# Low splits of the last block's projection moved from VectorE to GpSimd, with the convolution norm's means and sums placed inside the gate slices

## The chip, the cores and the metric

The kernel runs on one core of one Trainium2 chip. The metric is device microseconds of a whole execution; the median of three runs stands for a kernel. Engine names in the rows: PE is TensorE's matmul, PEld its weight load, DVE is VectorE, ACT is ScalarE, POOL is GpSimd, SP is SyncE.

## The reference, cut to what matters

Three blocks run one after the other on an activation of 512 tokens by 1024 channels, all in float32. The change lies in the third. Its first half is:

```python
h = rms_norm(x, pre_norm1[l]) * (1.0 + sc1) + sh1
proj = h @ w_in[l]                                # 1024 x 7168
u_glu, q, k, v, gate_logits = ...                 # 2048, 1024, 1024, 1024, 2048 columns
ua, ub = jnp.split(u_glu, 2, axis=-1)
u = ua * jax.nn.sigmoid(ub)
u = causal depthwise convolution of width 31 along the tokens, + conv_b[l]
u = jax.nn.silu(layer_norm(u, conv_ln_g[l], conv_ln_b[l]))
y_conv = u @ conv_w_out[l] + conv_b_out[l]
q1, q2, k1, k2 = rope(...)
att = causal_diff_attention(q1, q2, k1, k2, v, lam)
g_conv, g_att = jnp.split(jax.nn.sigmoid(gate_logits), N_BRANCH, axis=-1)
```

The layer norm takes its mean and its variance over the 1024 channels of a token.

## The kernel before, in words

**Layout.** Activations lie channels by tokens: a tile is 128 channels (partitions) by 512 tokens, and eight of them make 1024 channels. `A` is 48 such tiles, `W(i)` the i-th; `h` holds the projection's input; `ring` has four slots of 512 weight columns by 1024 rows. The eight PSUM banks hold a tile each; banks 0 to 3 take turns for projections, bank 4 and 5 serve rotations and norms.

**Three passes.** A float32 product is made of three reduced-precision matmuls. Each weight slice (128 columns of a granule by all 1024 rows, 128x1024 elements; for the values, two row blocks of 512 columns) is split: ScalarE writes its rounded high part to one of two slots (`split_high`, L457), then the low part, weight minus high, is written over the weight itself (`split_low`, L464). `three_passes` (L467 to L470) multiplies high by low input, high by high and low by high. A slice is 8 row blocks by three passes, 24 matmuls. The high slot of slice n+2 is free once TensorE has finished slice n; ScalarE waits for that, the low split for ScalarE, and TensorE (in `project_split`, L493) for the low split, through the semaphore `split_low`, counted over the whole kernel.

**The stage.** The projection of the last block (`in3_pe`, `in3_act`, `in3_dve`, L3154 to L3284) has 56 slices in this order: 16 for the gated unit (4 of `ub`, 4 of `ua`, twice), 8 of q, 8 of k, 8 of v, 8 of the attention gate (`ag`), 8 of the convolution gate (`cg`). The order of each engine's work is written out by hand; engines meet by semaphores alone.

- TensorE: the slices in order; during q and k, `rotate` (L3165) puts one rotation matmul into the next slice behind its second row block. Between the sixth and the seventh `cg` slice come the means of the convolution norm (`norm_mean`, L588: eight float32 matmuls against a constant matrix, summed in bank 5), once all channels are convolved. Behind the last slice come the eight sums of squares (`norm_sum`, L594, bank 4).
- ScalarE: before each tile's read a high split; it reads `ub` tiles through a sigmoid, copies q and k tiles (L3200) and v tiles, and reads gate tiles through a sigmoid (L3212, L3217). Then `norm_act`: eight squares (L614), with only two squares' buffers, so that the third waits for the first sum; the last two gate tiles (`last_two`); logarithm (L622) and exponential (L624) for the reciprocal root; eight silus (L648). ScalarE loads a function table where the function asks for another.
- VectorE: each low split of slices 2 to 55 (`split_next`, L3254), and between them what else it has: the product of `ua` and the gate (L3267), the convolution's 248 taps, the rotation's three operations per tile (L3274, L3277, L3278). A tap of channel tile c is one multiply-add of 128x512 elements: the first (L3245) starts the tile, the other 30 (L3247) add shifted copies, each waiting for the one before it. `conv(n)` issues the next n taps. After slice 55's split the remaining taps run out; then VectorE subtracts the mean (L664), and after ScalarE's root it scales (L672).
- GpSimd: nothing in blocks two and three.
- SyncE loads the weights, a granule of four slices (2 MB) at a time, into two ring slots.

**What follows.** `diff_pe` (L3300), the attention: its first scores (L3311) wait for all gate tiles to be read (`tile_read`) and for the norm's scaled tiles. ScalarE's first exponential of the attention is L3396, behind a table load (L3425).

Of the kernel before, what the change touches and what calls it, by code (L numbers as in the profile page):

```python
# [25 lines left out]
KD = D // P  # L26
# [217 lines left out]
def build(nc, w, out):  # L244
# [3 lines left out]
    with ctx:  # L248
# [170 lines left out]
        split_count, used_count = [0], [0]  # L419

        def number(slices):
            for i, s in enumerate(slices):
                s.q = split_count[0]
                s.before = slices[i - 2] if i >= 2 else None
                split_count[0] += 1
            return slices
# [32 lines left out]
        def split_low(eng, s, high, rhs=None, rhs_high=None, rhs_low=None):  # L459

            eng.wait_ge(sem("split_high"), s.q + 1)
            if rhs is not None:
                eng.tensor_tensor(parts(rhs_low(s.q % 2)), rhs, parts(rhs_high(s.q % 2)), ALU.subtract)
            eng.tensor_tensor(parts(s.raw()), s.raw(), parts(s.shaped(high(s.q % 2))), ALU.subtract)\  # L464
                .then_inc(sem("split_low"), 1)

# [5 lines left out]
        def project_begin(pe, slices, high, r_high, r_low, ready, first):  # L472

            for i, s in enumerate(slices):
                tile, w_high = s.g.first_tile + s.m, s.shaped(high(s.q % 2))
                pe.wait_ge(sem("split_low"), s.q + 1)
                bank_free(pe, tile)
                for k in range(s.g.kt):
                    if i == 0:
                        pe.wait_ge(*ready(k))  # L480
                    out = bank[tile % 4][:]
                    pe.matmul(out, parts(w_high[:, k, :]), parts(r_high(k)), start=(k == 0), stop=False)
                    pe.matmul(out, parts(s.raw()[:, k, :]), parts(r_high(k)), start=False, stop=False)
            for i, s in enumerate(slices):
                tile, w_high = s.g.first_tile + s.m, s.shaped(high(s.q % 2))
                for k in range(s.g.kt):
                    if i == 0:
                        first(k)
                    mm = pe.matmul(bank[tile % 4][:], parts(w_high[:, k, :]), parts(r_low(k)), start=False,
                                   stop=(k == s.g.kt - 1))  # L490
                mm.then_inc(sem("tile_ready"), 1)

        def project_split(pe, slices, high, r_high, r_low, first=None, between=None, behind=None):  # L493


            for i, s in enumerate(slices):
                g, tile = s.g, s.g.first_tile + s.m
                pe.wait_ge(sem("split_low"), s.q + 1)
                bank_free(pe, tile)
                w_high = s.shaped(high(s.q % 2))  # L500
                for k in range(g.kt):
                    if i == 0 and first:
                        first(k)
                    mm = three_passes(pe, bank[tile % 4][:], w_high[:, k, :], s.raw()[:, k, :], r_high(k), r_low(k),
                                      k == 0, k == g.kt - 1)
                    if k == 1 and between:
                        between()
                    if k == 5 and behind and i:
                        behind(i - 1)
                mm.then_inc(sem("tile_ready"), 1)  # L510

        def project_tokens_split(pe, slices, high, l_high, l_low, first):

            for i, s in enumerate(slices):
                g = s.g
                ends = s.k0 + 2 == g.kt
                pe.wait_ge(sem("split_low"), s.q + 1)
                for t in range(TT):
# [14 lines left out]
        def project_deep_split(pe, slices, high, r_high, r_low, start=True):  # L533

            for s in slices:
                g = s.g
                ends = g.tiles > 0 and s.k0 + 2 == g.kt
                pe.wait_ge(sem("split_low"), s.q + 1)
                for m in range(4):
# [313 lines left out]
        def in_pe(pe):  # L853
# [26 lines left out]
            for t in range(TT):  # L880
                tile, c = kv.first_tile + 2 + t, slice(t * P, (t + 1) * P)
                bank_free(pe, tile)
                for k in range(KD):
                    s = value_slices[k // 4]
                    pe.wait_ge(sem("split_low"), s.q + 1)
                    mm = three_passes(pe, bank[tile % 4][:, 0:256], in_x_high(k)[:, c], Hn(k)[:, c],
# [2251 lines left out]
        ag_slices, cg_slices = tile_slices(*L["ag3"]), tile_slices(*L["cg3"])  # L3138
        in3_slices = glu_slices + q_slices + k_slices + v3_slices + ag_slices + cg_slices
        for i, s in enumerate(in3_slices):  # L3140
            s.before = in3_slices[i - 2] if i >= 2 else None
# [12 lines left out]
        def in3_pe(pe):  # L3154
# [18 lines left out]
            project_split(pe, ag_slices, in3_high, in3_x_high, Hn)  # L3173
            project_split(pe, cg_slices[:6], in3_high, in3_x_high, Hn)
            norm_mean_pe(pe, lambda k: W(16 + k), ready=(seen("u_conved", KD),))
            project_split(pe, cg_slices[6:], in3_high, in3_x_high, Hn)
            norm_pe(pe, "conv_ln", None, conv_sq, mean=False)

        def in3_act(act):
# [43 lines left out]
            def last_two():  # L3223
# [3 lines left out]
            norm_act(act, "conv_ln", lambda k: W(16 + k), conv_sq, conv_r, eps,  # L3227
                     shift=lambda k: col("conv_ln_b_3", k), dst=lambda k: W(16 + k), func=ACT.Silu, between=last_two)

        TAPS = KD * CONV3  # L3230

        def in3_dve(dve):
# [20 lines left out]

            def split_next(n):  # L3254
                if n + 2 < len(in3_slices):
                    split_low(dve, in3_slices[n + 2], in3_high)

            for i in range(2):
                for m in range(4):
                    split_next(8 * i + m)  # L3260
                    if i:
                        conv(6)
                for m, tile in enumerate(tiles_of(*L[f"ua3{i}"])):
                    split_next(8 * i + 4 + m)
                    b = read_tile(dve, tile, m == 0)
# [3 lines left out]
            for n, tile in enumerate(rope_tiles):  # L3269
                raw, dst, t = W(14 + n % 2), W(24 + n), W(10 + n % 2)  # L3270
                split_next(16 + n)
                dve.wait_ge(sem("tile_read"), tile + 1)
                dve.wait_ge(sem("tables_in"), 32)
                step(dve.tensor_tensor(dst, raw, cos, ALU.mult))  # L3274
                conv(4)
                dve.wait_ge(*seen("rope_rotated", n + 1))
                step(dve.tensor_tensor(t, bank[4 + n % 2][:], sin, ALU.mult))  # L3277
                dve.tensor_tensor(dst, dst, t, ALU.add).then_inc(signal("roped"), 1)  # L3278
            for n in range(32, len(in3_slices)):
                split_next(n)  # L3280
                conv(6)
            conv(TAPS)
# [17 lines left out]
        def diff_pe(pe):  # L3300
            pe.wait_ge(sem("tile_read"), L["cg3"][-1].first_tile + 4)
            pe.wait_ge(*norm_at("conv_ln", "scaled", KD))

# [20 lines left out]
            def co_piece(n):  # L3324
# [3 lines left out]
                if k0 == 0:  # L3328
                    pe.wait_ge(sem("split_low"), s.q + 1)
                    pe.wait_ge(sem("tile_read"), tile)  # L3330
# [33 lines left out]
            scores(0)  # L3364
            scores(1)
            for u in range(len(dunits)):
                if u + 2 < len(dunits):
# [343 lines left out]
        vector_program = (block1_dve, block2_dve, block3_dve)  # L3711
        pool_program = (block1_pool,)
        block = ctx.enter_context(nc.Block())
# [132 lines left out]
```

## Time and profile before

| | us |
|---|---|
| median of three runs | 3140.04 |
| lowest and highest run | 3139.59, 3140.21 |
| span of the profiled execution, first to last instruction | 3138.8 |
| TensorE busy | 2872.8 |
| VectorE busy | 1638.2 |
| ScalarE busy | 1005.9 |
| GpSimd busy | 18.7 |
| slices of the projection on TensorE, about | 2177 to 2513 |
| first scores of the attention | 2531.48 |

The profile is that of one execution; its own time is given by its span, 3138.8 us, and what the measurement adds around it is the difference to the runs' times. All times in rows are microseconds from the span's start, unless they are means (ns). A row of a timeline gives start, duration, engine and line, the operation with output and inputs, and in brackets the idle time before it with the one that ended it. A row of groups gives busy time and mean duration, then the idle time of the engine just before the group's instructions. Matmul ends are modelled, so matmuls that follow each other are given as longer than the interval between their starts.

### The profile page before, as it was taken

Reading aid. Unit: us, or ns where it says so; the run is one execution under the profiler, and the core shown is the slowest. Engines: PE = TensorE matmul, PEld = TensorE weight load, DVE = VectorE, ACT = ScalarE, POOL = GpSimd, SP = SyncE. Lnnn points to the kernel's source line nnn. Section 1 sums busy time; section 2 is a strip of 40 time slices with the busy share of each in tenths; the row PEclk is TensorE's granted clock in tenths of the full one; section 3 lists DMA queues with packets and bytes.
Section 4 is the critical chain, followed back from the end, with each engine's and each line's share of the span. In section 5 each row is a group of like instructions: output and inputs, shape, how many; then the busy total and the mean of one; then the engine's idle time right before and its main releaser. Section 6 shows DMA issues by size and latency. Waiting matters only on the chain.

```text
span 3138.8 us, 37053 instructions
## 1 busy us (share of the span) xinstructions
PE 2872.8 (92%) x15172; PEld 2039.9 (65%) x15172; DVE 1638.2 (52%) x2659; ACT 1005.9 (32%) x1600; POOL 18.7 (1%) x36
## 2 busy tenths in 40 slices
PE   6997888998888899999998999998999978799999
PEld 4875755334343588775576788885867745568886
DVE  6676764332232553339343454545999868343444
ACT  3326233110100333624423222334222266333343
POOL 0000000000000000000000000000000000000000
PEclk9998989999999999999999999998999989999999
DMA  8431004899999522210321354510322200223220
GB/s 290 177 118 55 3 3 169 357 427 427 427 428 428 194 102 81 81 54 28 108 81 56 126 209 166 208 48 26 114 81 81 81 27 28 89 99 107 81 81 27
DMA packets 138178, 452.99 MB, mean 144 GB/s; under 512 B 7216, under 2 KB 10928, under 8 KB 125488
## 3 DMA queue, kind: packets, MB, share of 16 engines
q1 hardware_dynamic: 129968, 434.38, 36.4%
q10 hardware_dynamic: 5760, 8.14, 0.7%
q0 software_dynamic: 2304, 8.39, 0.7%
q8 instruction: 108, 1.77, 0.2%
q14 instruction: 38, 0.31, 0.0%
HBM read 446.70 MB, written 4.19 MB: 144 GB/s over the span
## 4 chain that ended last, share of the span: by engine, by line
PE 71%; DVE 13%; DMA 10%; ACT 3%; issue 2%; SPq 1%; DVEq 0%; ACTq 0%
PE bank L468 17%; PE bank L469 16%; PE bank L470 16%; DMA A<-in_expert_w 9%; PE bank L2022 4%; PE bank L2611 3%; DVE A L3247 2%; PE bank L594 2%; DVE ring_parts L464 1%; PE bank L1402 1%; PE bank L2042 1%; DMA ring<-in_w_ada 1%; PE bank L588 1%; PE bank L3165 1%; DVE small L3476 1%
## 5 line engine op out<-in xcount | busy, mean ns | idle before, releaser
L470 PE MATMUL bank<-A_parts,ring_parts 128*128 128x512 f32 (+1 forms) x1024 | 400.3, 391 | 0.0
L464 DVE TENSOR_TENSOR ring_parts<-ring,A_parts 128x1024 fp32r<-128x1024 f32 x198 | 241.6, 1223 | 271.4 <-ACT A_parts L457 271.2
L457 ACT ACTIVATE A_parts<-ring 128x1024 fp32r<-128x1024 f32 x198 | 208.1, 1054 | 503.2 <-PE bank L470 452.4
L468 PE MATMUL bank<-A_parts 128*128 128x512 f32 x744 | 295.6, 397 | 4.0 <-DVE ring_parts L464 3.8
L469 PE MATMUL bank<-A_parts 128*128 128x512 f32 (+2 forms) x752 | 289.8, 385 | 0.0
L468 PE MATMUL bank<-h_parts,A_parts 128*128 128x512 f32 (+1 forms) x720 | 281.9, 391 | 2.9 <-DVE h_parts L2478 2.3
L469 PE MATMUL bank<-h_parts,A_parts 128*128 128x512 f32 x680 | 265.6, 391 | 0.0
L470 PE MATMUL bank<-h_parts,ring_parts 128*128 128x512 f32 x664 | 259.6, 391 | 0.0
L2022 PE MATMUL bank<-ring,A 128*64 128x512 f32 (+1 forms) x960 | 219.0, 594 | 35.2 <-DMA ring<-in_expert_w 23.4
L470 PEld LDWEIGHTS bank<-A_parts,ring_parts 128*128 128x128 f32 (+1 forms) x1024 | 192.4, 188 | 41.5
L469 PE MATMUL bank<-ring_parts 128*128 128x512 f32 x528 | 207.3, 393 | 0.0
L457 ACT ACTIVATE ring_parts<-ring 128x1024 fp32r<-128x1024 f32 x88 | 93.2, 1061 | 318.8 <-PE bank L470 307.0
L470 PE MATMUL bank<-ring_parts 128*128 128x512 f32 x464 | 182.4, 393 | 0.0
L2022 PEld LDWEIGHTS bank<-ring,A 128*64 128x64 f32 (+1 forms) x960 | 72.4, 126 | 167.6 <-issue 166.2
L3247 DVE SCALAR_TENSOR_TENSOR A<-A,vecs 128x511 f32<-128x511 f32 (+14 forms) x240 | 176.4, 735 | 7.4
L468 PE MATMUL bank<-h_parts,ring_parts 128*128 128x512 f32 x432 | 176.5, 409 | 0.8 <-DVE ring_parts L464 0.6
L468 PEld LDWEIGHTS bank<-A_parts 128*128 128x128 f32 x744 | 140.1, 188 | 36.5 <-DVE ring_parts L464 5.0
L464 DVE TENSOR_TENSOR ring_parts<-ring,ring_parts 128x1024 fp32r<-128x1024 f32 x88 | 107.6, 1224 | 107.8 <-ACT ring_parts L457 106.7
L469 PEld LDWEIGHTS bank<-A_parts 128*128 128x128 f32 (+1 forms) x752 | 140.9, 187 | 30.4 <-issue 1.9
L468 PEld LDWEIGHTS bank<-h_parts,A_parts 128*128 128x128 f32 (+1 forms) x720 | 134.8, 187 | 33.0 <-issue 2.9
L469 PEld LDWEIGHTS bank<-h_parts,A_parts 128*128 128x128 f32 x680 | 128.3, 189 | 26.7 <-issue 0.5
L470 PEld LDWEIGHTS bank<-h_parts,ring_parts 128*128 128x128 f32 x664 | 125.2, 189 | 26.5
(594 smaller groups left out, 5041.8 us busy)
## 6 DMA issues: line engine op xcount, KB each, us to landing
ring<-in_expert_w SPq DMA_DIRECT2D x62, 2048.0 KB, 18.1
ring<-in_w_in SPq DMA_DIRECT2D x37, 2048.0 KB, 8.3
A<-in_expert_w SPq DMA_DIRECT2D x33, 2048.0 KB, 21.3
ring<-in_w_ada SPq DMA_DIRECT2D x24, 2048.0 KB, 12.5
ring<-in_w_ff SPq DMA_DIRECT2D x16, 2048.0 KB, 8.0
ring<-in_w_ffn_gate SPq DMA_DIRECT2D x5, 2048.0 KB, 7.9
ring<-in_w_ffn_up SPq DMA_DIRECT2D x5, 2048.0 KB, 7.8
ring<-in_w_o SPq DMA_DIRECT2D x4, 2048.0 KB, 8.0
```

The source lines that it names most:

```text
L457: act.activation(parts(s.shaped(high(s.q % 2))), s.raw(), ACT.Copy).then_inc(sem("split_high"), 1)
L464: eng.tensor_tensor(parts(s.raw()), s.raw(), parts(s.shaped(high(s.q % 2))), ALU.subtract)\
L468: pe.matmul(out, parts(w_high), parts(r_low), start=start, stop=False)
L469: pe.matmul(out, parts(w_high), parts(r_high), start=False, stop=False)
L470: return pe.matmul(out, parts(w_low), parts(r_high), start=False, stop=stop)
L588: mm = pe.matmul(bank[5][:], sq("mean"), src(k), start=(k == 0), stop=(k == KD - 1))
L594: pe.matmul(bank[4][:], sq("mean"), squares(k % 2), start=(k == 0), stop=(k == KD - 1)).then_inc(sem("norm_summed"), 1)
L1402: mm = pe.matmul(dst[o, at64(j)], s(a)[o, at64(j)], moving, start=True, stop=True)
L2022: mm = pe.matmul(bank[4 + j][own_, :], rows_t[:, k * P + own_.start:k * P + own_.stop], weights(s, j)[:, k * T:(k + 1) * T], start=(k == 0 ...
L2042: mm = pe.matmul(bank[h_][own_, :], hid_t[:, f * P + own_.start:f * P + own_.stop], wt[s][:, f, h_ * T:(h_ + 1) * T], start=(f == 0), stop ...
L2611: mm = pe.matmul(bank[tile % 4][:], ring_tile(g)[:, k, m * P:(m + 1) * P], rhs(k), start=(k == 0), stop=(k == KD - 1))
L3247: ins = dve.scalar_tensor_tensor(y[:, i:T], u[:, 0:T - i], tap, y[:, i:T], ALU.mult, ALU.add)
```

## The change

- The low splits of slices 4 to 55 are issued by GpSimd, in a loop of its own (`block3_pool`), with a semaphore of their own, `pool_low`; each waits for its high split. VectorE keeps those of slices 0 to 3, and issues slices 2 and 3 ahead of its loop. Every slice carries the semaphore and count on which TensorE waits for it (`s.low`).
- VectorE's loop holds gate products, rotations and taps alone; the rotation's tiles take five taps each instead of four, and what is left of the 248 runs in one piece behind them.
- The means of the convolution norm are put one by one inside `cg` slices 1 to 4 (positions `CONV_MEAN_AT`, slice and row block), each waiting for its own channel tile; the first also waits for all rotations, which use bank 5.
- The sums of squares are put behind the row blocks of the seventh `cg` slice, one each.
- ScalarE reads the last two gate tiles behind the norm's silus instead of ahead of its root.
- The attention's first two units of scores wait for the norm's root to have begun and for the centred tiles; the wait for all gate tiles stands behind them.

```diff
         def number(slices):
             for i, s in enumerate(slices):
+                lows["split_low"] += 1
+                s.low = ("split_low", lows["split_low"])
...
             eng.tensor_tensor(parts(s.raw()), s.raw(), parts(s.shaped(high(s.q % 2))), ALU.subtract)\
-                .then_inc(sem("split_low"), 1)
+                .then_inc(sem(s.low[0]), 1)
...
-                pe.wait_ge(sem("split_low"), s.q + 1)
+                pe.wait_ge(sem(s.low[0]), s.low[1])
...
                     if k == 5 and behind and i:
                         behind(i - 1)
+                    if among:
+                        among(i, k)
...
+        lows["split_low"] -= len(in3_slices) - 4
+        for i, s in enumerate(in3_slices[4:]):
+            s.low = ("pool_low", i + 1)
...
-            project_split(pe, cg_slices[:6], in3_high, in3_x_high, Hn)
-            norm_mean_pe(pe, lambda k: W(16 + k), ready=(seen("u_conved", KD),))
-            project_split(pe, cg_slices[6:], in3_high, in3_x_high, Hn)
-            norm_pe(pe, "conv_ln", None, conv_sq, mean=False)
+
+            def conv_mean(c):
+                if c == 0:
+                    pe.wait_ge(*seen("roped", 2 * KD))
+                pe.wait_ge(*seen("u_conved", c + 1))
+                norm_mean(pe, c, lambda k: W(16 + k))
+
+            def conv_sums(i, k):
+                if (i, k) in CONV_MEAN_AT:
+                    conv_mean(CONV_MEAN_AT.index((i, k)))
+                if i == 6:
+                    norm_sum(pe, "conv_ln", k, conv_sq)
+
+            project_split(pe, cg_slices, in3_high, in3_x_high, Hn, among=conv_sums)
+
+        CONV_MEAN_AT = ((0, 3), (0, 6), (1, 3), (1, 6), (2, 3), (2, 6), (3, 2), (3, 5))
...
             norm_act(act, "conv_ln", lambda k: W(16 + k), conv_sq, conv_r, eps,
-                     shift=lambda k: col("conv_ln_b_3", k), dst=lambda k: W(16 + k), func=ACT.Silu, between=last_two)
+                     shift=lambda k: col("conv_ln_b_3", k), dst=lambda k: W(16 + k), func=ACT.Silu)
+            last_two()
...
-            def split_next(n):
-                if n + 2 < len(in3_slices):
-                    split_low(dve, in3_slices[n + 2], in3_high)
-
+            for s in in3_slices[2:4]:
+                split_low(dve, s, in3_high)
             for i in range(2):
                 for m in range(4):
-                    split_next(8 * i + m)
                     if i:
                         conv(6)
                 for m, tile in enumerate(tiles_of(*L[f"ua3{i}"])):
-                    split_next(8 * i + 4 + m)
...
-                split_next(16 + n)
...
-                conv(4)
+                conv(5)
...
-            for n in range(32, len(in3_slices)):
-                split_next(n)
-                conv(6)
             conv(TAPS)
...
         def diff_pe(pe):
-            pe.wait_ge(sem("tile_read"), L["cg3"][-1].first_tile + 4)
-            pe.wait_ge(*norm_at("conv_ln", "scaled", KD))
+            pe.wait_ge(*norm_at("conv_ln", "std", 1))
+            pe.wait_ge(*norm_at("conv_ln", "centered", KD))
...
             scores(0)
             scores(1)
+            pe.wait_ge(sem("tile_read"), L["cg3"][-1].first_tile + 4)
...
-        pool_program = (block1_pool,)
+        def block3_pool(pool):
+            for s in in3_slices[4:]:
+                split_low(pool, s, in3_high)
+
+        pool_program = (block1_pool, block3_pool)
```

## Rows read from the trace of the kernel before

**Rows 1.** The page's head and its line of busy times.

```profile
span 3138.8 us, 37053 instructions
...
PE 2872.8 (92%) x15172; PEld 2039.9 (65%) x15172; DVE 1638.2 (52%) x2659; ACT 1005.9 (32%) x1600; POOL 18.7 (1%) x36
```

**Rows 2.** Windows: busy us (x operations) by engine, PE clock, DMA share.

```profile
2268.00:2379.00 111.00, 105.25 (x416) 76.56 (x415) 99.86 (x132) 24.26 (x33) 0.00 (x0) 1.00 0.24 84
2379.00:2443.00 64.00, 64.00 (x285) 52.97 (x284) 60.83 (x78) 19.07 (x24) 0.00 (x0) 1.00 0.24 82
...
2514.00:2534.00 20.00, 7.97 (x23) 2.94 (x21) 6.97 (x16) 18.03 (x26) 0.00 (x0) 0.74 0.31 105
```

**Rows 3.** Groups of VectorE, 2204 to 2494: busy, mean | idle before.

```profile
L3247 DVE SCALAR_TENSOR_TENSOR A<-A,vecs 128x511 f32<-128x511 f32 (+14 forms) x240 | 176.4, 735 | 7.4
L464 DVE TENSOR_TENSOR ring_parts<-ring,ring_parts 128x1024 fp32r<-128x1024 f32 x48 | 58.8, 1224 | 13.9 <-ACT ring_parts L457 12.9
L3278 DVE TENSOR_TENSOR A<-A 128x512 f32<-128x512 f32 x16 | 11.1, 692 | 0.5
L3277 DVE TENSOR_TENSOR A<-bank,A 128x512 f32<-128x512 f32 x16 | 11.1, 691 | 0.5
L3274 DVE TENSOR_TENSOR A<-A 128x512 f32<-128x512 f32 x16 | 10.9, 683 | 0.0
L3267 DVE TENSOR_TENSOR A<-bank,A 128x512 f32<-128x512 f32 x8 | 5.5, 683 | 0.0
L3245 DVE TENSOR_SCALAR A<-A,vecs 128x512 f32<-128x512 f32 x8 | 4.3, 543 | 0.1
```

**Rows 4.** Timeline of VectorE: start us, duration us, line.

```profile
2204.35 0.68 DVE L3267 TENSOR_TENSOR A<-bank,A 128x512 f32<-128x512 f32 x1
...
2488.50 1.23 DVE L464 TENSOR_TENSOR ring_parts<-ring,ring_parts 128x1024 fp32r<-128x1024 f32 x1
2489.64 4.51 DVE L3247 SCALAR_TENSOR_TENSOR A<-A,vecs 128x487 f32<-128x487 f32 x6
```

**Rows 5.** Timeline of ScalarE: rotations, gates, norm.

```profile
2274.28 1.06 ACT L457 ACTIVATE ring_parts<-ring 128x1024 fp32r<-128x1024 f32 x1 [5.34 <-PE bank L470]
...
2281.17 1.06 ACT L457 ACTIVATE ring_parts<-ring 128x1024 fp32r<-128x1024 f32 x1 [5.34 <-PE bank L470]
...
2438.66 1.06 ACT L457 ACTIVATE ring_parts<-ring 128x1024 fp32r<-128x1024 f32 x1 [3.89 <-PE bank L470]
...
2444.10 1.06 ACT L457 ACTIVATE ring_parts<-ring 128x1024 fp32r<-128x1024 f32 x1 [3.90 <-PE bank L470]
...
2495.59 1.06 ACT L457 ACTIVATE ring_parts<-ring 128x1024 fp32r<-128x1024 f32 x1 [4.18 <-PE bank L470]
...
2497.15 1.28 ACT L630 ACT_TABLE_LOAD   x1
...
2521.99 1.28 ACT L622 ACT_TABLE_LOAD   x1
...
2523.99 1.28 ACT L624 ACT_TABLE_LOAD   x1
...
2527.22 5.01 ACT L648 ACTIVATE A<-A,vecs 128x512 f32<-128x512 f32 x8
...
2533.57 0.37 ACT L3396 ACTIVATE h<-bank,small 128x128 f32<-128x128 f32 x1
```

**Rows 6.** Groups of TensorE, 2495 to 2534: the sums, the means.

```profile
L594 PE MATMUL bank<-ring,square 128*128 128x512 f32 x16 | 7.6, 612 | 0.0
L588 PE MATMUL bank<-A,square 128*128 128x512 f32 x16 | 7.0, 592 | 0.0
```

**Rows 7.** Groups of GpSimd over the whole span.

```profile
L1982 POOL COPY A<-A 128x1 uint32 x16 | 2.9, 181 | 940.6 <-POOLq L1979 557.3 <-PE bank L2010 383.3
```

**Rows 8.** Timeline of ScalarE in the norm before the stage.

```profile
2146.09 0.69 ACT L622 ACTIVATE A<-bank,small 128x512 f32<-128x512 f32 x1 [1.22 <-PE bank L594]
2146.81 0.63 ACT L624 ACTIVATE A<-A 128x512 f32<-128x512 f32 x1
```

More of the change, by code:

```diff
@@ L419, in build @@
         split_count, used_count = [0], [0]
+        lows = {"split_low": 0}
         def number(slices):
             for i, s in enumerate(slices):
+                lows["split_low"] += 1
+                s.low = ("split_low", lows["split_low"])
                 s.q = split_count[0]
@@ L491, in project_begin, with project_split @@
                 mm.then_inc(sem("tile_ready"), 1)
-        def project_split(pe, slices, high, r_high, r_low, first=None, between=None, behind=None):
+        def project_split(pe, slices, high, r_high, r_low, first=None, between=None, behind=None, among=None):
             for i, s in enumerate(slices):
                 g, tile = s.g, s.g.first_tile + s.m
-                pe.wait_ge(sem("split_low"), s.q + 1)
+                pe.wait_ge(sem(s.low[0]), s.low[1])
                 bank_free(pe, tile)
@@ L516, in project_tokens_split @@
                 ends = s.k0 + 2 == g.kt
-                pe.wait_ge(sem("split_low"), s.q + 1)
+                pe.wait_ge(sem(s.low[0]), s.low[1])
                 for t in range(TT):
@@ L537, in project_deep_split @@
                 ends = g.tiles > 0 and s.k0 + 2 == g.kt
-                pe.wait_ge(sem("split_low"), s.q + 1)
+                pe.wait_ge(sem(s.low[0]), s.low[1])
                 for m in range(4):
@@ L884, in in_pe @@
                     s = value_slices[k // 4]
-                    pe.wait_ge(sem("split_low"), s.q + 1)
+                    pe.wait_ge(sem(s.low[0]), s.low[1])
                     mm = three_passes(pe, bank[tile % 4][:, 0:256], in_x_high(k)[:, c], Hn(k)[:, c],
@@ L3328, in co_piece @@
                 if k0 == 0:
-                    pe.wait_ge(sem("split_low"), s.q + 1)
+                    pe.wait_ge(sem(s.low[0]), s.low[1])
                     pe.wait_ge(sem("tile_read"), tile)
```

## The prediction

> **What bounds the kernel now.** I read the page first. GpSimd works 18.7 of 3138.8 us [rows 1], so the change hands work to an engine that is idle for the whole of the last block. Then I cut the stage into stretches [rows 2]. TensorE is at 100% of its clock and busy 105.25 of 111 us while q and k are rotated, and 64.00 of 64.00 us over the values and the first gates; VectorE is busy 99.86 of 111 and 60.83 of 64 beside it. So two engines are nearly full, TensorE by a little more. From 2514 to 2534 us it turns round: TensorE works 7.97 of 20 us at a granted clock of 0.74 (between its two levels of 1.2 and 2.4 GHz), ScalarE 18.03. That is the convolution norm standing alone between the projection and the attention. A stage of 330 us with TensorE full leaves little to win in its body; the bubble behind it, and the lag of VectorE in its last slices, are what can be had.
>
> The DVE groups of the stretch [rows 3] say what VectorE does: 240 taps at 735 ns, 8 first taps, 16 rotations of three operations, 8 gate products, and 48 low splits at 1224 ns. The DVE timeline [rows 4] shows how they stand: a split of 1.23 us, then six taps from 2489.64, with no idle time. The ACT rows [rows 5] give TensorE's pace, because each high split starts 0.2 us after TensorE lets go of a slice: 2438.66 to 2444.10 is one slice, 5.44 us; the nine intervals from 2444.10 to 2495.59 take 51.49 instead of 48.96.
>
> **The change, part by part.**
>
> *Splits leave VectorE.* TensorE gets back the 51.49 - 48.96 = 2.5 us in which its slices waited behind taps. In the rest of the stage the intervals are 5.44 already, or 6.89 in the rotations (2274.28 to 2281.17), where the copy on ScalarE sets the pace; nothing is won there.
>
> *Splits on GpSimd.* 52 of them, of duration p. The trace has no elementwise GpSimd operation but a copy of one column, 181 ns [rows 7]. From below p is the VectorE split's 1.22 us [rows 3]. From above I take what TensorE can stand: a slice of 5.44 less the 0.2 to release and ScalarE's 1.1 us leaves 4.1 us; beyond it every second slice waits for the excess, as there are two slots. The ends are a factor 3.4 apart and no row is near GpSimd's speed, so I take their geometric middle, 2.2 us. By itself such a split costs TensorE nothing: 0.2 + 1.1 + 2.2 = 3.5 of 5.44. If that cover goes, above 4.1, the excess counts some 18 times (36 slices outside the rotations, half of them). The Trainium skill (GPSIMD Engine Reference, Elementwise — side-by-side cycle accounting) times a two-input operation on 2048 elements at 4497 ns against 2293 for VectorE; an estimate by that page for 1024 is 2.25 us. No run here shows it.
>
> *What a GpSimd split costs VectorE.* The ends are nothing, and all of p (VectorE stands still while GpSimd reads). Of VectorE's 304 remaining operations in the stretch, 272 (240 taps and 32 rope products) take both operands from the same memory that GpSimd reads; 24 read a bank and 8 have one operand [rows 3]. So nearly nothing would be spared if the two exclude each other, and nothing at all is paid if they don't. I take the upper end, on judgement: no row of before has the two beside each other. The Trainium skill (SBUF — State Buffer, Who interferes with whom) says that a VectorE instruction with two inputs there and a GpSimd instruction that reads there block each other, the second "fully blocks". By that rule the sum is the one below, and without it the first rival; no run here shows it yet.
>
> *VectorE's end by that.* Without splits its work from 2204.35 is 176.4 + 11.1 + 11.1 + 10.9 + 5.5 + 4.3 = 219.3 us plus 8.4 of gaps [rows 3], 227.7. Until the taps end GpSimd makes some 47 splits (VectorE makes that many now): 47 x 2.24 = 105.3. About 6 of those lie beside operations that read a bank (16.6 us of them, at GpSimd's share of a third) or beside VectorE's own waits. Taps end at 2204.4 + 227.7 + 105.3 - 6 = 2531.4. Now they end at 2489.64 + 4.51, about 2494.1 [rows 4]. That is 37.3 us later.
>
> *Means in gate slices 1 to 4.* The last waits for all taps at k=5 of the fourth slice. TensorE stands there, and behind that wait everything else on its queue: the mean 0.9 (7.0 for eight [rows 6]), 1.4 of the slice, two slices 10.9, then the slice with the sums. ScalarE's gate reads need tiles behind the same point.
>
> *Sums in the 7th slice.* The first sum stands behind the slice's first three matmuls but its square comes late: slice 6's end starts a high split, a sigmoid and a table load, as now from 2495.59 to 2497.15 + 1.28 = 2498.4 [rows 5], then a square of 0.6. That is 3.7 us after the slice's end against 0.7: a stall of 3.0, new. The slice with eight sums is then 5.44 + 7.0.
>
> *Behind the sums.* Two table loads (before L622 and L624) go, since no sigmoid comes between the preload and the root: in the norm before the stage the two operations follow each other with none [rows 8]. Root and exponent then take 1.6 us, scaling and silu to 7.9 behind the sums (load 1.28, eight silus 5.0), the two gate reads with their load to 10.3, the exponent's load 1.28: first attention exponent at sums + 11.6. The last slice (5.44) and the first scores lie beside that. In all, from the taps' end: 0.9 + 1.4 + 10.9 + 3.0 + 12.4 + 11.6 = 40.2; now 2533.57 - 2494.1 = 39.5 [rows 5]. So 0.7 us longer, and the new order gives nothing back if the taps are late.
>
> *The rest.* Both early splits on VectorE ahead of the loop, conv(5) for conv(4) in the rotations, other semaphore numbers, the wait of the attention moved: nothing; the first is hidden behind TensorE's first slices, the second by 5 x 0.77 + 2.1 = 6.0 under the 6.89 of a rotation. No DMA is issued or moved; no DMA or SP work stands on GpSimd's queue there.
>
> **Sum.** +37.3 + 0.7 = +38 on the profiled execution, whose span is 3138.8 us; the median of three is 3140.04, the 1.2 between being what lies around the span. 3140.0 + 38 = 3178.
>
> **Rivals.**
>
> *Splits that cost VectorE nothing* (not slower). Then taps end near 2204 + 228 + waits, before gate slice 1, which starts near 2460, and TensorE never stands. Slice 6 ends at 2495.4 - 2.5 + 7.0 = 2499.9, sums end 3.0 + 12.4 later at 2515.3, first exponent at 2526.9 against 2533.57 now: -6.6, so 3133.4. It lies at the bound of 0.2% (6.3 us, about what a measurement can tell from no change). For it: nothing in the trace shows that the engines meet. Against it: 272 two-operand operations beside 52 of the same kind.
>
> *Exclusion, but a short split.* TensorE reaches the last mean's place at about 2487. Taps end there for p = 1.25, and each 0.1 us of p adds 4.7. Under p = 1.39 it is faster, above 1.52 slower than 0.2%. Against: p must be almost VectorE's own. 3140.
>
> *GpSimd starves.* A tap lasts 0.735 us and 7.4 / 240 = 0.03 us are idle before it [rows 3]. If GpSimd can't get in between, it works when VectorE waits: seldom in the first two thirds, and never in the last run of 248 - 144 = 104 taps, 80 us in which TensorE stands after two slices (10.9). +69, less the 6.6 of the first rival, plus some 5 in the slices before: about 3207. For it: gaps of 30 ns. Against: each tap waits for its predecessor, so the way is open once each time.
>
> *The change doesn't do what it says:* p over 4.1 with no exclusion would pace TensorE by GpSimd; at 4.6, 18 times 0.5 us eat the 6.6. That is in the second rival's outcome.
>
> **Chances.** Exclusion at p from 1.6 to 3: 0.52, its own range 3146 to 3205. Free splits 0.30, half of it and a bit (0.18) over 0.2% faster, 0.12 within. Short or paced 0.08 (0.03 faster, 0.05 same). Starvation 0.10. So faster 0.21, same 0.17, slower 0.62. Cases of both signs hold most of the chance; the range from 3130 to 3212 takes in the first rival's body and most of the others. Left out: p toward 4.1 under exclusion (37 + 47 x 1.9, some +125) and long starvation, 0.1 together, and 0.03 below.
>
> **What would show it.** In the changed profile: GpSimd with 52 operations of 1024 elements, their mean giving p. If right, taps still last 0.735 but their idle gaps, or their durations, grow by about 2 us once per slice; the taps' last start lies near 2530; TensorE has one long wait at a mean, released by L3247, in gate slice 4 or before; its granted clock may fall there. The table loads at L622 and L624 are gone, and the first sum waits some 3 us for its square. It is wrong if tap groups are as dense as before beside the GpSimd splits: then the first rival holds and the taps are over by 2460. If high splits are done long before GpSimd begins, starvation holds. If TensorE waits for GpSimd in every slice with p over 4, the pace was GpSimd's own.

## The result and the profile after

The changed kernel takes 3174.5 us (median of four runs, 3168.5 to 3177.2) against 3139.8 for the kernel before: a ratio of 1.0108, 95% interval 1.0096 to 1.012. It is slower by 34.7 us; the forecast was 38. The page's head of the changed kernel, against [rows 1], with GpSimd's line of the forty slices of the span:

```profile
span 3173.9 us, 37030 instructions
...
PE 2883.7 (91%) x15172; PEld 2050.7 (65%) x15172; DVE 1670.5 (53%) x2607; ACT 1004.4 (32%) x1598; POOL 151.3 (5%) x88
...
POOL 0000000000000000000000000001333300000000
```

The span grew by 35.1 us. GpSimd's busy time went from 18.7 to 151.3 us, which is the 52 splits, and VectorE's from 1638.2 to 1670.5 although it makes 52 splits fewer. The groups of VectorE over the projection (busy us, mean ns | idle before) answer to [rows 3]:

```profile
L3269 DVE SCALAR_TENSOR_TENSOR A<-A,vecs 128x511 f32<-128x511 f32 (+14 forms) x240 | 248.3, 1035 | 8.2
L3295 DVE TENSOR_TENSOR A<-A 128x512 f32<-128x512 f32 x16 | 21.0, 1315 | 0.5
L3291 DVE TENSOR_TENSOR A<-A 128x512 f32<-128x512 f32 x16 | 17.4, 1088 | 0.0
L3294 DVE TENSOR_TENSOR A<-bank,A 128x512 f32<-128x512 f32 x16 | 11.1, 691 | 0.5
L3267 DVE TENSOR_SCALAR A<-A,vecs 128x512 f32<-128x512 f32 x8 | 8.5, 1059 | 0.1
L3285 DVE TENSOR_TENSOR A<-bank,A 128x512 f32<-128x512 f32 x8 | 5.5, 692 | 14.1 <-PE bank L474 13.8
```

The 240 taps are the same instructions as before, and they take 248.3 us where they took 176.4. The two rope products with both operands in SBUF went from 11.1 and 10.9 to 21.0 and 17.4. The two groups that read a bank, L3294 and L3285, stand where they stood, 11.1 and 5.5, although they too write to SBUF: what is held goes by the operands read. In all VectorE's operations grew by 71.9 + 9.9 + 6.5 + 4.2 = 92.5 us. GpSimd's group in the changed kernel:

```profile
L468 POOL TENSOR_TENSOR ring_parts<-ring,ring_parts 128x1024 fp32r<-128x1024 f32 x52 | 132.6, 2549 | 1438.2 <-ACT ring_parts L461 1438.2
```

A split takes 2.55 us with its own waiting, so p was not far from the 2.2 assumed. 49 of the 52 begin before the taps' end. What a meeting of the two looks like is seen where the rotations leave single operations; first VectorE's timeline, then GpSimd's:

```profile
2377.54 2.85 DVE L3295 TENSOR_TENSOR A<-A 128x512 f32<-128x512 f32 x1
...
2390.71 0.69 DVE L3294 TENSOR_TENSOR A<-bank,A 128x512 f32<-128x512 f32 x1
2391.44 2.02 DVE L3295 TENSOR_TENSOR A<-A 128x512 f32<-128x512 f32 x1
```

```profile
2377.51 2.34 POOL L468 TENSOR_TENSOR ring_parts<-ring,ring_parts 128x1024 fp32r<-128x1024 f32 x1 [4.94 <-ACT ring_parts L461]
2390.43 2.47 POOL L468 TENSOR_TENSOR ring_parts<-ring,ring_parts 128x1024 fp32r<-128x1024 f32 x1 [10.58 <-ACT ring_parts L461]
```

GpSimd starts at 2377.51 and is done at 2379.85; the VectorE sum that starts 0.03 us behind it takes 2.85 us instead of 0.69 and ends 0.54 behind GpSimd's end, that is, it did its work after GpSimd's. In the second meeting GpSimd works from 2390.43 to 2392.90. The VectorE product at 2390.71 reads a bank and takes its 0.69 us; the one behind it, with two SBUF operands, takes 2.02 and ends 0.56 behind GpSimd. A meeting among the taps has one part more. The tap that is running when the split begins is not held, and the split then lasts longer, up to 2.87 us instead of 2.39; the next tap is held and ends 0.52 to 0.55 us behind the split. So whichever began first is finished first, and the other does its work behind it. 47 of the 49 splits meet VectorE's work like this (the other two lie ahead of its first product), and the 92.5 us are 1.97 for each of these.

The length of a held operation counts as busy, not as idle time: a reader who looks for idle time on VectorE finds 8.2 us before the taps, where it was 7.4.

The windows answer to [rows 2] (busy us and number of operations for TensorE, its weight loads, VectorE, ScalarE and GpSimd, then the granted clock):

```profile
2268.00:2379.00 111.00, 93.55 (x358) 67.95 (x356) 107.63 (x114) 21.61 (x27) 36.09 (x15) 0.94 0.21 78
2379.00:2443.00 64.00, 59.94 (x244) 47.38 (x245) 62.03 (x63) 15.72 (x21) 24.24 (x10) 0.95 0.19 66
2514.00:2534.00 20.00, 9.15 (x26) 6.67 (x27) 15.17 (x23) 1.55 (x2) 2.40 (x1) 0.66 0.15 55
```

In the rotations TensorE falls from 105.25 to 93.55 busy, now behind VectorE, and in the window that begins at 2514 its granted clock is 0.66, after it had stood. Here are a narrower window (same columns) and the last two means, one ahead of TensorE's wait and one behind it:

```profile
2525.00:2529.30 4.30, 4.30 (x9) 2.71 (x10) 2.27 (x4) 0.00 (x0) 0.00 (x0) 0.50 0.00 0
```

```profile
2509.62 1.02 PE L594 MATMUL bank<-A,square 128*128 128x512 f32 x2
...
2524.85 2.08 PE L594 MATMUL bank<-A,square 128*128 128x512 f32 x2 [12.12 <-DVE A L3269]
```

Behind the wait TensorE works at the lower of its two levels, and the same mean takes twice as long. Who waited for whom from 2185 to 2570 us (total us, times, longest):

```profile
PE bank L3174 <- ACT A L3221: 21.5, 16, 8.6
PE bank L594 <- DVE A L3269: 12.1, 1, 12.1
```

TensorE waited 21.5 us for copies of the rotations (ScalarE's, which themselves wait for VectorE's products), where it was 5.7 before, and 12.1 us in one piece at the last mean for a tap. VectorE's timeline at the end of the taps, against [rows 4]:

```profile
2494.93 2.60 DVE L3267 TENSOR_SCALAR A<-A,vecs 128x512 f32<-128x512 f32 x1
2497.56 27.23 DVE L3269 SCALAR_TENSOR_TENSOR A<-A,vecs 128x511 f32<-128x511 f32 x30
2527.03 4.87 DVE L670 TENSOR_TENSOR A<-A,bank 128x512 f32<-128x512 f32 x8 [2.24 <-PE bank L594]
2559.43 5.39 DVE L678 SCALAR_TENSOR_TENSOR A<-A,vecs,ring 128x512 f32<-128x512 f32 x8 [27.53 <-ACT ring L630]
```

The taps end at 2497.56 + 27.23 = 2524.8. ScalarE's timeline of the gates and the norm, against [rows 5]:

```profile
2507.76 1.06 ACT L461 ACTIVATE ring_parts<-ring 128x1024 fp32r<-128x1024 f32 x1 [5.71 <-PE bank L474]
...
2529.52 1.06 ACT L461 ACTIVATE ring_parts<-ring 128x1024 fp32r<-128x1024 f32 x1 [20.22 <-PE bank L474]
...
2541.00 1.06 ACT L461 ACTIVATE ring_parts<-ring 128x1024 fp32r<-128x1024 f32 x1 [3.90 <-PE bank L474]
...
2543.85 1.15 ACT L620 ACTIVATE ring<-A 128x512 f32<-128x512 f32 x2
...
2558.05 0.69 ACT L628 ACTIVATE ring<-bank,small 128x512 f32<-128x512 f32 x1 [2.42 <-PE bank L600]
2558.77 0.63 ACT L630 ACTIVATE ring<-ring 128x512 f32<-128x512 f32 x1
...
2560.71 5.02 ACT L654 ACTIVATE A<-A,vecs 128x512 f32<-128x512 f32 x8
...
2569.44 0.37 ACT L3411 ACTIVATE h<-bank,small 128x128 f32<-128x128 f32 x1
```

The high split at 2529.52 comes 21.8 us after the one before it: TensorE in gate slice 4. After slice 6 (2541.00) the first two squares end at 2545.0, and the loads at L628 and L630, the former L622 and L624, are gone.

To compare executions I count from the stage's first high split in the projection, 2183.09 before and 2186.77 in the changed kernel. The 3.7 us between these lie ahead of everything that the change touches; other kernels' profiles, with nothing changed there either, have it anywhere from 2182.6 to 2186.5.

| us from the stage's first high split | taps' end | first exponential of the attention |
|---|---|---|
| before | 311.1 | 350.5 |
| changed | 338.0 | 382.7 |
| E1, taps in banks, GpSimd's splits | 278.6 | 347.0 |
| E2, taps in banks, VectorE's splits | 313.1 | 352.2 |
| E3, GpSimd's splits, norm as before | 344.3 | 384.0 |
| E4, norm's new order alone | 310.9 | 345.2 |
| E5, half the splits on GpSimd | 324.1 | 362.4 |
| E6, copies instead of splits | 286.1 | 347.0 |
| E7, fills instead of splits | 274.2 | 347.1 |
| E8, all together | 278.1 | 337.5 |

So 32.2 us are lost in the stage: 27.0 until the taps' end, 5.2 from there on. Behind the first exponential the changed kernel takes 604.5 us, the kernel before 605.2. E1, E6 and E7 end their taps at different times and reach the exponential at the same one: once the taps end that early, they no longer decide it.

### The profile page after: what moved, and what is told of

It reads as the page before. It is cut to its first block, busy times and chain, and to the rows that moved or that the text cites. A ratio compares the mean times of both kernels' runs of the same rounds, so it can differ in the third digit from the quotient of the medians.

```text
span 3173.9 us, 37030 instructions
## 1 busy us (share of the span) xinstructions
PE 2883.7 (91%) x15172; PEld 2050.7 (65%) x15172; DVE 1670.5 (53%) x2607; ACT 1004.4 (32%) x1598; POOL 151.3 (5%) x88
## 4 chain that ended last, share of the span: by engine, by line
PE 66%; DVE 19%; DMA 9%; ACT 3%; issue 2%; SPq 1%; DVEq 0%; ACTq 0%
PE bank L472 15%; PE bank L474 15%; PE bank L473 15%; DMA A<-in_expert_w 9%; DVE A L3269 8%; PE bank L2028 4%; PE bank L2617 3%; PE bank L600 2%; PE bank L1408 1%; PE bank L2048 1%; DVE ring_parts L468 1%; DMA ring<-in_w_ada 1%; DVE A L3291 1%; DVE small L3491 0%; PE bank L594 0%
## 5 line engine op out<-in xcount | busy, mean ns | idle before, releaser
L474 PE MATMUL bank<-h_parts,ring_parts 128*128 128x512 f32 x664 | 259.4, 391 | 0.0
L3269 DVE SCALAR_TENSOR_TENSOR A<-A,vecs 128x511 f32<-128x511 f32 (+14 forms) x240 | 248.3, 1035 | 8.2
L468 POOL TENSOR_TENSOR ring_parts<-ring,ring_parts 128x1024 fp32r<-128x1024 f32 x52 | 132.6, 2549 | 1438.2 <-ACT ring_parts L461 1438.2
L472 PE MATMUL bank<-h_parts,ring_parts 128*128 128x512 f32 x432 | 186.3, 431 | 0.6 <-DVE ring_parts L468 0.6
## 6 DMA issues: line engine op xcount, KB each, us to landing
ring<-in_expert_w SPq DMA_DIRECT2D x62, 2048.0 KB, 17.4
A<-in_expert_w SPq DMA_DIRECT2D x33, 2048.0 KB, 21.3
```

The lines of the kernel that those rows point to most:

```text
L472: pe.matmul(out, parts(w_high), parts(r_low), start=start, stop=False)
L474: return pe.matmul(out, parts(w_low), parts(r_high), start=False, stop=stop)
L3269: ins = dve.scalar_tensor_tensor(y[:, i:T], u[:, 0:T - i], tap, y[:, i:T], ALU.mult, ALU.add)
```

## The experiments

The theory: while GpSimd reads its operands from SBUF, a VectorE operation that begins then and has two operands there stands still. The rivals: GpSimd's own pace; any work of GpSimd slowing VectorE; the norm's new order.

**E1: the taps' sums in PSUM, splits on GpSimd.** The changed kernel, with one operand of each tap moved out of SBUF:

```diff
-                    u, y = W(c), W(16 + c)
+                    u, y = W(c), bank[6 + c % 2]
...
-                        ins = dve.scalar_tensor_tensor(y[:, i:T], u[:, 0:T - i], tap, y[:, i:T], ALU.mult, ALU.add)
+                        to = y if i < CONV3 - 1 else W(16 + c)
+                        if i == CONV3 - 1:
+                            step(dve.tensor_copy(to[:, 0:i], y[:, 0:i]))
+                        ins = dve.scalar_tensor_tensor(to[:, i:T], u[:, 0:T - i], tap, y[:, i:T], ALU.mult, ALU.add)
```

> The changed kernel, with the convolution summed in the two PSUM banks that are idle in the stage (6 and 7): a tap then reads one operand from SBUF and one from a bank; one small copy per channel tile is added. Exclusion at the SBUF read side: taps stay at 0.735 us beside GpSimd's splits, their sum falls from 248 to about 177 us, they are over before gate slice 1, TensorE has no wait at a mean, and the time is that of the first rival, 3133 (3130 to 3137). Rival, that any VectorE work is slowed by a busy GpSimd, or that GpSimd's own pace or the new order of the norm costs the time: taps keep their 248 us or the time stays at 3174 within 5.

Measured: 3136.7 us, ratio 0.9987 (0.9978 to 0.9996). VectorE's groups, and GpSimd's:

```profile
L3272 DVE SCALAR_TENSOR_TENSOR bank<-A,vecs,bank 128x511 f32<-128x511 f32 (+28 forms) x232 | 171.7, 740 | 7.9
L3298 DVE TENSOR_TENSOR A<-A 128x512 f32<-128x512 f32 x16 | 25.5, 1592 | 0.5
L3267 DVE TENSOR_SCALAR bank<-A,vecs 128x512 f32<-128x512 f32 x8 | 6.5, 809 | 0.1
L3272 DVE SCALAR_TENSOR_TENSOR A<-A,vecs,bank 128x482 f32<-128x482 f32 x8 | 5.7, 716 | 0.3
```

```profile
L468 POOL TENSOR_TENSOR ring_parts<-ring,ring_parts 128x1024 fp32r<-128x1024 f32 x52 | 124.6, 2396 | 1406.2 <-ACT ring_parts L461 1406.2
```

With the same 52 splits beside them the taps take 171.7 + 5.7 = 177.4 us; the longest of the 240 lasts 0.76 us, where in the changed kernel it was 2.96. The 37.8 us between the changed kernel and this one are what the taps' second SBUF operand costs in the kernel's time. (The taps' sums are also written to a bank here; that this isn't what frees them is seen in the rope's L3294 and the gate product L3285 of the changed kernel, which read a bank, write to SBUF and are not held.) The rope sum (L3298), which still has two, is held in its turn: 25.5 us for 16. GpSimd's split now takes 2.40 us instead of 2.55: beside two-operand taps it waits for the running one. The time is at the upper edge of what was expected; the tail is 3.2 us longer than I had worked out, the sums' slice again (the granted clock there was 0.82).

**E2: the control, the same banks with VectorE's splits.** The edit of E1 on the kernel before.

> The kernel before, with the same move of the convolution's sums to banks 6 and 7: the control for the run beside it. If a tap costs the same with its sum in a bank: 3140 within 3 (eight copies of 30 columns, some 0.1 us each). If bank access makes a tap slower by 0.05 us, 240 of them add 12 us to VectorE's queue and the time goes to about 3150; if it makes it faster, below 3137.

Measured: 3143.4 us, ratio 1.0009 (1.0000 to 1.0018).

```profile
L3250 DVE SCALAR_TENSOR_TENSOR bank<-A,vecs,bank 128x511 f32<-128x511 f32 (+28 forms) x232 | 171.5, 739 | 7.1
L3245 DVE TENSOR_SCALAR bank<-A,vecs 128x512 f32<-128x512 f32 x8 | 6.5, 809 | 0.1
```

A tap costs the same in a bank, 739 ns; the 8 first taps cost 0.27 us more and the copies 0.19 each. So the banks by themselves don't make the kernel faster, and the gain of E1 over the changed kernel is not theirs.

**E3: splits on GpSimd, norm as before.** The changed kernel with the diff's edits to `CONV_MEAN_AT`, `conv_sums`, `last_two` and `diff_pe` undone.

> The changed kernel with the convolution norm put back as before (means behind the sixth gate slice, sums behind the last, last two gate tiles ahead of the root). Exclusion: taps end where they do in the changed kernel, 338 us behind the stage's first high split, and 38 to 40 us lie from there to the first exponential of the attention instead of 44.7: 3168 to 3172. Rival, that the new order of the norm makes the loss: 3140.

Measured: 3173.2 us, ratio 1.01 (1.0084 to 1.0115), the changed kernel's time within its scatter and 1 us above what was expected.

```profile
L3257 DVE SCALAR_TENSOR_TENSOR A<-A,vecs 128x511 f32<-128x511 f32 (+14 forms) x240 | 256.6, 1069 | 8.2
```

The splits alone make the whole loss. From the taps' end to the exponential it is 39.8 us, as expected, but the taps end 6 us later than in the changed kernel, which I had not foreseen: TensorE isn't held at the means, so all 52 splits begin ahead of the taps' end instead of 49, and the taps grow to 256.6 us.

**E4: the norm's new order, splits on VectorE.** The kernel before with the norm as the changed kernel has it, except that the means stand in gate slices 5 and 6, where VectorE's taps are done; against the changed kernel:

```diff
-        CONV_MEAN_AT = ((0, 3), (0, 6), (1, 3), (1, 6), (2, 3), (2, 6), (3, 2), (3, 5))
+        CONV_MEAN_AT = ((4, 0), (4, 1), (4, 2), (4, 3), (4, 4), (4, 5), (4, 6), (5, 7))
```

> The kernel before, all low splits on VectorE, with the norm's new order alone; the eight means stand in gate slices 5 and 6 (the last behind slice 6's last row block), since with VectorE's splits the taps end only there. Sums in slice 7 as in the change. My working of the tail: slice 6 and means end at 2502.4, sums 15.4 later, first exponential 11.6 behind them, 2529.4 against 2533.6: 3136 (3134 to 3139). Rival, that the new order costs: over 3142.

Measured: 3135.6 us, ratio 0.9983 (0.9974 to 0.9992): the half of the change that was no part of the loss wins 4.8 us, with the means at these places. The first exponential comes 5.3 us earlier, 4.2 were expected.

**E5: every second split on GpSimd.** Norm and VectorE's loop are those of the kernel before; the first lines below are against the changed kernel, the last two against the kernel before:

```diff
-        for i, s in enumerate(in3_slices[4:]):
+        pooled = in3_slices[4::2]
+        for i, s in enumerate(pooled):
             s.low = ("pool_low", i + 1)
...
-                if n + 2 < len(in3_slices):
+                if n + 2 < len(in3_slices) and in3_slices[n + 2] not in pooled:
```

> Norm and VectorE's loop as before, but every second of slices 4 to 55 gets its low split from GpSimd (26 splits). The price per split read from the changed kernel: VectorE's operations grew by 92.5 us over the 50 splits ahead of the taps' end, 1.85 us each, and VectorE is spared 1.15 each. Exclusion: taps and rope products grow by 26 x 1.85 = 48 us, VectorE's queue by 18 in all, of which up to 9 go into its idle time: 3147 to 3156, between the two kernels. Rival, that the loss comes only where GpSimd makes every split (its pace, or a queue that can't keep up): 3140 or less, since VectorE is spared 30 us.

Measured: 3154.7 us, ratio 1.0044 (1.0028 to 1.0059).

```profile
L3261 DVE SCALAR_TENSOR_TENSOR A<-A,vecs 128x511 f32<-128x511 f32 (+14 forms) x240 | 219.4, 914 | 7.8
L468 DVE TENSOR_TENSOR ring_parts<-ring,ring_parts 128x1024 fp32r<-128x1024 f32 x27 | 33.0, 1223 | 12.3 <-ACT ring_parts L461 11.9
```

The taps grew by 43.0 us and the rope products, 15.2 and 14.6 for 10.9 and 11.1, by 7.8: 50.8 for 26 splits, 1.95 each against 92.5 / 49 = 1.89 in the changed kernel (the expectation counts 50 splits there, the trace has 49). The price is per split, and half the splits lose 14 us where all lose 35. A split on VectorE costs it 1.14 us, from its start to the next operation's [rows 4]; one on GpSimd costs VectorE 1.9.

**E6 and E7: what GpSimd does in its turn.** In the changed kernel `split_low` on GpSimd is replaced by a copy (one operand read) and by a fill (none):

```diff
-                split_low(pool, s, in3_high)
+                pool.wait_ge(sem("split_high"), s.q + 1)
+                pool.tensor_copy(parts(s.raw()), parts(s.shaped(in3_high(s.q % 2)))).then_inc(sem("pool_low"), 1)
```

```diff
-                split_low(pool, s, in3_high)
+                pool.wait_ge(sem("split_high"), s.q + 1)
+                pool.memset(parts(s.raw()).bitcast(F32), 0.0).then_inc(sem("pool_low"), 1)
```

> The changed kernel in which GpSimd copies the high part over the weight instead of subtracting it, one operand read instead of two; the low part of these weights is left out. Exclusion by reading: taps are still held, each hit tap for about as long as the copy lasts less its start, so their sum lies between 177 and 248 us in proportion to the copy's duration. Rival, that only a two-operand GpSimd operation collides: taps back at 176 to 180.

> The changed kernel in which GpSimd fills the weight's place with zeros, reading nothing; the low part of these weights is left out. If it is the read side that the two engines share for two-operand operations: taps 176 to 180 us, rope products at 11 us a group, time 3131 to 3139. Rival, that a busy GpSimd holds VectorE whatever it does: taps grow by about the fill's duration per slice.

Measured: 3136.5 and 3137.8 us, one run each. E6, VectorE and GpSimd:

```profile
L3269 DVE SCALAR_TENSOR_TENSOR A<-A,vecs 128x511 f32<-128x511 f32 (+14 forms) x240 | 196.3, 818 | 8.2
```

```profile
L3730 POOL CAST ring_parts<-ring_parts 128x1024 fp32r<-128x1024 f32 x52 | 57.8, 1112 | 1473.2 <-ACT ring_parts L461 1473.2
```

E7, VectorE and GpSimd:

```profile
L3269 DVE SCALAR_TENSOR_TENSOR A<-A,vecs 128x511 f32<-128x511 f32 (+14 forms) x240 | 176.7, 736 | 8.2
L3267 DVE TENSOR_SCALAR A<-A,vecs 128x512 f32<-128x512 f32 x8 | 4.3, 543 | 0.1
```

```profile
L3730 POOL MEMSET ring_parts<- 128x1024 f32 x52 | 49.8, 957 | 1481.8 <-ACT ring_parts L461 1481.8
```

Beside copies of 1.11 us the taps take 196.3 us, 19.9 more than 176.4, and L3291 17.9 for 10.9: 26.9 for 52 copies, 0.5 each. Beside fills of 0.96 us, nearly as long, they take 176.7, nothing more. So it is GpSimd's reading that holds VectorE, with one operand as with two, and its writing doesn't. The copies cost a quarter of what the splits cost, though they last nearly half as long. A meeting in E6, on VectorE and on GpSimd, says why:

```profile
2289.18 1.13 DVE L3291 TENSOR_TENSOR A<-A 128x512 f32<-128x512 f32 x1 [0.43 <-ACT A L3221]
```

```profile
2288.73 1.03 POOL L3730 CAST ring_parts<-ring_parts 128x1024 fp32r<-128x1024 f32 x1 [5.84 <-ACT ring_parts L461]
```

The product ends 0.55 us behind the copy, as held operations end behind splits, and loses 0.44 us by it. A held tap ends 0.51 to 0.54 behind the copy and typically takes 1.40 us instead of 0.74, a loss of about 0.65 beside a copy of 1.04; behind a split of 2.39 the loss is typically 2.0. The difference of the losses is that of the durations, 1.35: in both cases about 0.4 us of GpSimd's operation costs nothing. Eight of the 52 copies held nothing, and sixteen held only a product that began 0.45 us or more into the copy.

**E8: all together.** E1, with the norm pulled forward, since the taps are over at the first gate slice, and the rope's product left in its bank:

```diff
-                step(dve.tensor_tensor(t, bank[4 + n % 2][:], sin, ALU.mult))
-                dve.tensor_tensor(dst, dst, t, ALU.add).then_inc(signal("roped"), 1)
+                step(dve.tensor_tensor(bank[4 + n % 2][:], bank[4 + n % 2][:], sin, ALU.mult))
+                dve.tensor_tensor(dst, dst, bank[4 + n % 2][:], ALU.add).then_inc(signal("roped"), 1)
...
-                if i == 6:
+                if i == 3:
...
-        CONV_MEAN_AT = ((0, 3), (0, 6), (1, 3), (1, 6), (2, 3), (2, 6), (3, 2), (3, 5))
+        CONV_MEAN_AT = ((0, 4), (0, 5), (0, 6), (0, 7), (1, 0), (1, 1), (1, 2), (1, 3))
...
+                for k in range(KD):
+                    dve.wait_ge(*norm_at("conv_ln", "centered", k + 1))
+                    norm_square(dve, "conv_ln", k, W(16 + k), conv_sq)
```

On ScalarE the root follows gate read 4 and the silus gate read 6.

> E1 further: the rope's product stays in its bank, so that its sum has one SBUF operand; means in gate slices 1 and 2, squares on VectorE, sums in gate slice 4, root right behind slice 4's read, silus behind slice 6's read. TensorE stands nowhere in the gate slices: from 2460.7 eight slices and 14 us of means and sums end at 2518.2, the first exponential 2.1 us later (two reads and a table load), against 2533.6: 3127 (3124 to 3131). Rival, that ScalarE's table loads (five in the last four slices) delay the high splits: over 3133.

Measured: 3127.8 us, ratio 0.9962 (0.9949 to 0.9976): faster than both kernels, by 12.6 and 46.7 us. Its ScalarE timeline:

```profile
2496.11 1.06 ACT L461 ACTIVATE ring_parts<-ring 128x1024 fp32r<-128x1024 f32 x1 [10.65 <-PE bank L474]
...
2497.68 1.28 ACT L3243 ACT_TABLE_LOAD   x1
2498.97 0.69 ACT L628 ACTIVATE ring<-bank,small 128x512 f32<-128x512 f32 x1
...
2510.74 5.02 ACT L3250 ACTIVATE A<-A,vecs 128x512 f32<-128x512 f32 x8
...
2518.76 0.60 ACT L3238 ACTIVATE A<-bank 128x512 f32<-128x512 f32 x1 [1.09 <-PE bank L474]
2519.37 1.28 ACT L3451 ACT_TABLE_LOAD   x1
2520.67 0.37 ACT L3422 ACTIVATE h<-bank,small 128x128 f32<-128x128 f32 x1
```

The root lies inside the gate slices, and the first exponential starts 1.9 us after the last slice's read begins. It comes 337.5 us into the stage, 13.0 before where it was.

## Why the prediction was right

**The mechanism and the sign** were those of the forecast: exclusion, on every split. The row that told it, taps growing by about 2 us once per slice, was named beforehand as the sign; that operations which read a bank are spared was a term of the forecast (the 6 us) and is seen in L3294 and L3285. The rule of the Trainium skill (SBUF — State Buffer, Who interferes with whom) that I weighed agrees on all four counts that the runs could show: two SBUF operands are held beside a reading GpSimd (2.85 us for 0.69), one SBUF operand beside a bank is not (E1), a fill holds nothing (E7), and the operation that began first runs whole before the other does its work (the held one ends 0.52 to 0.55 us behind).

**The duration p**, 2.2 as a geometric middle of 1.22 and 4.1, measured 2.40 where taps didn't hold it (E1) and 2.55 where they did. The estimate of 2.25 from the page's figure (the Trainium skill, GPSIMD Engine Reference, Elementwise — side-by-side cycle accounting) was 0.15 short.

**What a split costs VectorE.** This is the term that was mis-sized. I had (105.3 - 6) / 47 = 2.1 us per split; it was 92.5 / 47 = 1.97 for those that held something, or 1.89 for the 49 that began before the taps' end. A GpSimd operation of 2.4 us holds VectorE for less than its length: the forecast charged all of p, and the trace shows about 0.4 us of each that isn't paid, since the running operation is let finish and the held one ends 0.53 us behind GpSimd where by itself it takes 0.74. Bank reads spared little: nine of the 47 splits had one beside them and cost 1.3 to 1.9 us instead of 2.0. The first gate product also started 2.2 us earlier in the stage (19.0 us into it against 21.3), since no split stands ahead of it any more. Together 6.8 + 2.2 are most of the 10.3 us by which the taps' end was forecast too late (37.3, measured 27.0); about 1 us is rounding and gaps.

**Where TensorE stands.** I put all of it at the last mean, and the trace has only 12.1 us there. The rest came earlier, in the rotations, where a late VectorE holds up ScalarE's copies: one interval between high splits is 17.05 us there, others 11.62 and 12.92, for 6.89. The sum doesn't change, since the taps' end decides both ways, but a reader of my list of what to look for would have expected one long wait.

**From the taps' end on** I had 40.2 us and measured 44.7. To slice 4's end it is 4.5 us instead of 2.3, two slices take 11.5 instead of 10.9, the sums' slice 17.1 instead of 15.4; the part behind the sums was right to 0.1 (11.5 for 11.6). TensorE had just stood and its granted clock in that window was 0.66. The excess is the clock's: 4.3 us at 0.50 behind the wait for the taps, and again a low clock behind the 2.9 us that TensorE stands before the first sum (E1, where TensorE stands only there, works at 0.50 for some 6 us behind it, and its sums' slice takes 18.4). I had named the fall among the signs and put no price on it. That error and the one on the hold, of opposite sign, partly cancel. In the stage the forecast was 38 us and the traces show 32.2; the rest of the 35.1 us between the two profiled executions is 3.7 us ahead of the stage, where the change does nothing, less 0.7 behind it. So a forecast within 3.5 us of the result is luckier than its terms.

**The sums' slice** does stall as worked out: the squares begin 2.9 us after slice 6's split starts, in the changed kernel and in E1. E8 has none (0.4 us), but it changes too much else to price the stall alone.

**The rivals.** Splits that cost VectorE nothing: no, by the groups and by E1, which is that rival made true, and which gave 3136.7 where its working gave 3133.4. Short splits: p was 2.4, not 1.4. Starvation: GpSimd's splits took 2.55 us against 2.40, so it waited 0.15 on average, and 2.87 at most, so it never lost its turn for longer than the running tap. One bound of the forecast was off by its own rule: 4.7 us for each 0.1 of p puts p = 3 at about 3214, outside the stated 3205 and 3212. GpSimd's own pace: E1 and E8 run at full pace with 2.4 us.

## What to carry to other kernels

An idle GpSimd is free only for work that doesn't read SBUF beside two-operand VectorE work there: price a moved operation at what it holds, here 1.9 us of VectorE for 1.14 saved, and not at nothing because GpSimd is idle. If one operand of the VectorE work can live in an idle PSUM bank at the same cost per operation, the two engines run side by side, and then the offload pays. Count held time from durations, since the profile calls it busy, and test the parts of a bundled change apart: here the norm's order alone won 5 us (E4), and the splits alone lost 33 (E3).

## What the runs showed of the hardware that was not expected

- The first tap (L3267) reads one SBUF operand and writes SBUF, and two of the eight were held too: 2.60 us at 2494.93 for its usual 0.54. Moved to a bank (E1, E2) it takes 0.81 us and is never held (807 to 814 ns), though three of the eight began inside a split in E1. With copies it kept 0.54, but none began inside a copy. The same section of the Trainium skill (SBUF — State Buffer, Who interferes with whom) names this kind of operation as one that can enter a two-port mode, and then holds GpSimd or is held by it. The Trainium skill (VectorE: DVE Perf Modes, Mode 2×_2P — use both read ports for one tensor) gives that mode two results per cycle, in SBUF alone; the 0.27 us between 0.54 and 0.81 would fit, as an estimate by that page's clock of 0.96 GHz: half of 512 elements. No run here changes the mode by itself.
- A busy GpSimd was slowed by VectorE as well, but by 0.15 us per split on average (2.55 against 2.40) and 0.5 at most.
- GpSimd's fill of 128x1024 took 0.96 us and its copy 1.11, its subtraction 2.40: the second operand costs more than the first.
